# An earlier place for one ScalarE block, a split projection and fewer filler matmuls, in a one-core attention and expert layer

## The chip, the cores and the metric

The kernel runs on one core of a Trainium2 chip. The metric is the device time of one execution in microseconds (us). TensorE does the matmuls (the profile writes PE, and PEld for its weight loads), ScalarE is ACT, VectorE is DVE, GpSimd is POOL and SyncE is SP. The engines run their own instruction streams in order and meet only through semaphores.

## The reference

One layer over 1024 prompt tokens and one sample of 32 tokens, model width 1024, all in float32:

```
h = RMSNorm(x); z = h @ W_in -> qA, kA, vA, qB, kB, vB
mixer A: 8 query heads, 2 key heads, window of 128, sinks, rotary on 16 dims
mixer B: 8 heads, own chunk of 64 and 8 before it, bias by distance
x = x + W_out @ concat(RMSNorm_a(out_A), RMSNorm_b(out_B))
x = x + HierMoE(RMSNorm(x))     # top 1 of 4 groups, then top 2 of 8 experts
```

The expert stage is 32 gated experts of hidden width 256. The outputs are the new x and the newest keys and values of both mixers.

## The kernel before

The tokens stand in nine tiles of 128 rows: eight of the prompt and one of the sample. The sample's tile is the eighth in order (index `SAMPLE` = 7) and the last prompt tile is the ninth (`LAST` = 8). The program has four stages.

**Projection in.** z and the transposed queries and keys of all tiles, up to about 290 us of the span.

**Attention.** A loop over v, one step for a pair of heads, eight steps a tile, so 72 pairs and three steps to drain. Every engine has its own copy of that loop and the pairs are pipelined over the steps. In step v TensorE turns the probabilities of pair v-1, makes the scores of pair v+1, turns back the output of pair v-3 (`pair_back`, L1501, which needs ScalarE's copy `pair_out`, L776) and sums the values of pair v-2 (L1488). Between these it does pieces of the output projection of the tile before (L1569), of the router (L1522) and the transposes of finished rows (`turn_rows`, L1595 and L1506). In the first 14 steps there is no such work yet, and `keep_busy` (L1356) issues matmuls whose result nobody reads. ScalarE in step v: `pair_out(v - 3)`, `copy_pt` (L796), `turned_out` (L849), `probs` (the exponentials, L810), pieces, then the second `copy_pt` and `probs`, and pieces. VectorE adds the bias (L1110), copies, divides, and adds the residual (L1063).

**What follows a finished tile.** When the last pair of tile t is divided (`divide`, in step 8(t+1)+2 on VectorE), `squares_out(t)` (L822) on ScalarE squares its two halves with sums and takes the roots by Ln and Exp; `norm_out(t)` (L1055) on VectorE scales the rows in step 8(t+1)+3; TensorE turns them in step 8(t+1)+4. Later pieces do the output projection, the residual, its squares (L835), the second norm, and the router's logits.

**Tail and experts.** After the loop comes the last tile alone: `last_out` (L1640) is its output projection in two column halves, `positions` (L1646) sums the membership table `mb` of the first seven tiles over tokens with bfloat16 matmuls, and VectorE picks experts and slots. Then 24 steps of 128 gathered rows each run through the experts (L1701 and L1719). The 3 MB of an expert come over the SP queue into a ring of six. Experts 1 to 4 are loaded once attention is over, expert 5 once both halves of `last_out` are done (`s_op`), and each later one once the step that frees its place is done (L539).

What the later text needs of the code, on ScalarE and on TensorE:

```
if v % 8 == 3 and v >= 8:
    squares_out(v // 8 - 1)
...
last_out(0)
pe.wait_ge(s_mb, 1)
positions(0, EARLY).then_inc(s_cum, 1)
last_out(1)
keep_busy(17)
```

VectorE runs here, in this order: the choice for tiles 0 to 6 (which ends with `mb`), the first residual half, `weights`, `find_slots` (L1205 to L1197, waits for `s_cum`), the second residual half (L1063, waits for `s_op`), and from there everything up to the slot tables.

Of the kernel before, what the change touches and what calls it, by code (L numbers as in the profile page):

```python
# [28 lines left out]
KD = D // P  # L29
# [30 lines left out]
SAMPLE, LAST = NT - 2, NT - 1  # L60
# [49 lines left out]
def build(nc, d, o):  # L110
    ctx = ExitStack()
    with ctx:
        def sem(name):
            return ctx.enter_context(nc.semaphore(name))
# [149 lines left out]
        def bank(n, a=0, b=512):  # L264
            return ps[:, n * 512 + a:n * 512 + b]
# [67 lines left out]
        s_op = sem("out_projected")  # L333
# [126 lines left out]
        def pt_of(u):  # L460
            _, m, h = units[u]
            return (pt_a, pt_b)[m][:, h % 2]
# [8 lines left out]
        def pieces(do, u):  # L471

            for t in (u // 16 - 3, u // 16 - 2, u // 16 - 1):
                if 0 <= t < LAST:
                    do(t, u - 16 * (t + 1))
# [190 lines left out]
        def _(act):  # L666
# [5 lines left out]
            for c in range(5):  # L672
                a, n = CHUNK_AT[c], KD * CHUNK[c]
# [14 lines left out]
            def rstd(out, ms):  # L688

                chain.link(nc.scalar.activation(out, ms, ACT.Ln, bias=eps))  # L690
                return nc.scalar.activation(out, out, ACT.Exp, scale=-0.5)
# [76 lines left out]
            def pair_out(v):  # L768

                if not 0 <= v < NV:  # L770
                    return
                for x in s_pv:
                    act.wait_ge(x, v + 1)
                if v >= 2:
                    act.wait_ge(s_ob, v - 1)
                nc.scalar.activation(outt[:, v % 2], pv_ps, ACT.Copy).then_inc(s_ott, 1)  # L776

            def copy_pt(u):

                if not 0 <= u < NU:  # L780
                    return
                _, _, _, _, tiles, _ = unit_info(u)
                cut = (len(tiles) + 1) // 2
                act.wait_ge(s_pt, u + 1)
                rest = tiles[cut:]
                if not rest:
                    act.sem_inc(s_pta, 1)
                    return
                if u >= 4:
                    act.wait_ge(s_pv[u % 2], u // 2 - 1)  # L790
                c0 = 0
                full = [x for x in rest if x[2] == P]
                ins = None
                if full:
                    c0 = len(full) * P
                    ins = nc.scalar.activation(pt_of(u)[:, cut * P:cut * P + c0], bank(5, 0, c0), ACT.Copy)  # L796
                if len(full) < len(rest):
                    n = rest[-1][2]
                    ins = nc.scalar.activation(pt_of(u)[0:n, cut * P + c0:cut * P + c0 + P], bank(5, c0, c0 + P)[0:n], ACT.Copy)
                ins.then_inc(s_pta, 1)  # L800

            def probs(u):

                if u >= NU:
                    return
                t, m, h, segs, tiles, width = unit_info(u)
                act.wait_ge(s_sp, u + 1)
                c = stat_at(m, h)
                shift = negm[:, t % 2, c:c + 1]
                nc.scalar.activation(sp[:, u % 4, 0:width], sp[:, u % 4, 0:width], ACT.Exp, scale=-1.0,  # L810
                                     bias=shift, accum_out=psum_e[:, t % 2, c:c + 1]).then_inc(s_p, 1)
                if m == 0:
                    if t >= 1:
                        act.wait_ge(s_on, u // 2 - 7)
                    nc.scalar.activation(esink[:, h:h + 1], sinks[:, h:h + 1], ACT.Exp, bias=shift).then_inc(s_es, 1)

            def squares_out(t):
                act.wait_ge(s_on, 8 * (t + 1))
                if t >= 1:
                    act.wait_ge(s_og, 2 * t)  # L820
                for m in range(2):
                    ins = nc.scalar.activation(junk[:, 512 * m:512 * m + 512], row[:, t, 512 * m:512 * m + 512], ACT.Square,  # L822
                                               scale=512 ** -0.5, accum_out=sso[:, m:m + 1])
                chain.link(ins)
                rstd(rso, sso).then_inc(s_so, 1)
# [12 lines left out]
            def turned_out(v):  # L838

                turn = turn_of(v)  # L840
                if turn is None:
                    return
                kind, t, half = turn
                made, done = ((s_t1, s_ota), (s_t2, s_h2a))[kind]
                act.wait_ge(made, 2 * t + half + 1)
                if kind == 0 and half == 0 and t >= 2:
                    for r in range(2):
                        act.wait_ge(s_r[r], t - 1)
                nc.scalar.activation(turned[t % 2][:, 4 * half:4 * half + 4], bank(5).rearrange("p (g c) -> p g c", g=4),  # L849
                                     ACT.Copy).then_inc(done, 1)  # L850
# [3 lines left out]
            for v in range(NV + 3):  # L854
                pair_out(v - 3)
                copy_pt(2 * v - 2)
                turned_out(v)
                probs(2 * v + 2)
                if v % 8 == 3 and v >= 8:
                    squares_out(v // 8 - 1)  # L860
                pieces(act_pieces, 2 * v)
                copy_pt(2 * v - 1)
                probs(2 * v + 3)
                pieces(act_pieces, 2 * v + 1)
            def choice_exps(n):

                t0, t1 = ((0, EARLY), (EARLY, NT))[n]
                act.wait_ge(s_gx, n + 1)
                nc.scalar.activation(gex[:, t0:t1], gex[:, t0:t1], ACT.Exp).then_inc(s_gxe, 1)
# [4 lines left out]
                act.wait_ge(s_v12, n + 1)  # L874
                nc.scalar.activation(e12[:, t0:t1], e12[:, t0:t1], ACT.Exp).then_inc(s_v12e, 1)

            squares_out(LAST)
            act.wait_ge(s_t1, 2 * LAST + 1)
            for r in range(2):
                act.wait_ge(s_r[r], LAST - 1)  # L880
# [465 lines left out]
        def _(pe):  # L1346
# [6 lines left out]
            def keep_busy(n, b=2):  # L1353

                for _ in range(n):
                    mm(bank(b, 0, P), ident, ident, start=True, stop=True)  # L1356
# [251 lines left out]
            for v in range(NV + 3):  # L1608
                if v == 1:
                    pe.wait_ge(s_tea, 2 + 2 * NT)  # L1610
                    pe.wait_ge(s_tev, 2 + 2 * NT)
                transpose_probs(2 * v - 2)
                scores(v + 1)
                turn_rows(v)
                pieces(pe_pieces, 2 * v)
                pair_back(v - 3)
                rows_turned(v)
                transpose_probs(2 * v - 1)
                pieces(pe_pieces, 2 * v + 1)
                values(v - 2)  # L1620
                pieces(route_pieces, 2 * v)
                pieces(route_pieces, 2 * v + 1)
                if 1 <= v < FIRST_OUT:
                    keep_busy(14 if v == 11 else 5 - v // 4, 6)
            turn_logits(SAMPLE)
            keep_busy(16)
            pe.wait_ge(s_og, 2 * NT)
# [1 line left out]
            for half in range(2):  # L1629
                for c in range(4):  # L1630
                    k = 4 * half + c
                    ins = nc.tensor.transpose(bank(6 + half, c * P, c * P + P), row[:, LAST, k * P:k * P + P], ident)
# [2 lines left out]
            pe.wait_ge(s_ota, 2 * LAST + 1)  # L1635
            pe.wait_ge(s_otv, 1)

            def last_out(n):
                for c in range(KD):
                    ins = mm(bank(6 + n), turned[LAST % 2][:, c], w_out[:, c, 512 * n:512 * n + 512], start=(c == 0), stop=(c == KD - 1))  # L1640
                ins.then_inc(s_op, 1)

            def positions(t0, t1):
                for t in range(t0, t1):
# [1 line left out]
                        ins = mm(ps[:, t * NE:t * NE + NE], tri if s == t else ones, mb[:, s], start=(s == 0), stop=(s == t))  # L1646
                return ins

            last_out(0)
            pe.wait_ge(s_mb, 1)  # L1650
            positions(0, EARLY).then_inc(s_cum, 1)
            last_out(1)
            keep_busy(17)
            pe.wait_ge(s_h2, NT)
            for half in range(2):
# [12 lines left out]
            for s in range(NT):  # L1668
                ins = mm(ps[:, NT * NE:NT * NE + NE], ones, mb[:, s], start=(s == 0), stop=(s == NT - 1))
# [3 lines left out]
            for n in range(4):  # L1673
                ins = mm(bank(1, 0, 2 * NSTEP), late_row[:, n], late_block[:, n].rearrange("p a c -> p (a c)"),
                         start=False, stop=(n == 3))
# [56 lines left out]
            for s in range(NSTEP):  # L1732
# [11 lines left out]
                if s in (3, 4):  # L1744

                    pe.wait_ge(s_oin, s - 2)
                    for n in range(NT):
                        ins = mm(bank(7, 0, 2 * NOVER), over_row[:, n], over_block[:, n].rearrange("p a c -> p (a c)"),
                                 start=(s == 3 and n == 0), stop=(s == 4 and n == NT - 1))
# [5 lines left out]
            with pe.If(nov > 0):  # L1755
                with pe.Fori(0, NOVER) as i:
                    with pe.If(i < nov):
                        pe.wait_ge(v_g, i * 16 + 16)
                        for g in range(8):
                            ins = nc.tensor.transpose(bank(2 + g // 4, g % 4 * P, g % 4 * P + P), xg[:, 0, g * P:g * P + P], ident)  # L1760
# [4 lines left out]
                        for k in range(KD):  # L1765
                            ins = mm(bank(0), xgt[:, 0, k], ring[0][:, k * 512:(k + 1) * 512], start=(k == 0), stop=(k == KD - 1))
                        ins.then_inc(v_gu, 1)
                        pe.wait_ge(v_h, i + 1)
                        for f in range(2):
                            ins = nc.tensor.transpose(bank(4, f * P, f * P + P), hd[:, 0, f * P:f * P + P], ident)  # L1770
# [4 lines left out]
                        for f in range(2):  # L1775
                            for n in range(2):
                                a = 2 * KD * FF + f * D + n * 512
                                ins = mm(bank(5 + n), hdt[:, 0, f], ring[0][:, a:a + 512], start=(f == 0), stop=(f == 1))
# [100 lines left out]
```

## Time and profile before

| | us |
|---|---|
| median of 3 runs | 1012.1 |
| lowest and highest run | 1010.02, 1012.64 |
| the profiled execution, its time | 1008.8 |
| its span, first to last instruction | 1007.0 |
| TensorE busy in the span | 951.3 |
| VectorE busy | 376.1 |
| ScalarE busy | 318.7 |

The profiled execution took 1.8 us beyond its span and is 3.3 us under the median. Busy times of TensorE are modelled at their ends, since matmuls are pipelined; starts are recorded. In a row of the timeline the first number is the start in the span, the second the duration; "x4" is four instructions of a kind, of which a float32 matmul or transpose of the program can be two; what stands in brackets is the idle time of the engine just before, and the instruction that ended it.

### The profile page before, as it was taken

What the parts mean: (1) busy time and instruction counts of PE and PEld (TensorE: products, weight loads), DVE (VectorE), ACT (ScalarE), POOL (GpSimd) and SP (SyncE); (2) the same over time, 40 slices, a digit from 0 to 9 for tenths busy, and PEclk for the clock granted to TensorE, in tenths of its full rate; (3) what the DMA queues carried; (4) which work ended last, traced back from release to release, by engine and by line L of the source; (5) the groups of instructions that cost most, each with busy time, mean ns of one, the idle gap of its engine ahead of it and who ended that gap; (6) DMA issues with size and microseconds to landing.
All of it is one profiled execution on the core that took longest, in us unless ns stands there. A gap on an engine that the chain in (4) does not pass through costs nothing. (4 is left out here: it accounts for less than half of the span.)

```text
span 1007.0 us, 16231 instructions
## 1 busy us (share of the span) xinstructions
PE 951.3 (94%) x6113; PEld 483.2 (48%) x6113; DVE 376.1 (37%) x1087; ACT 318.7 (32%) x937; POOL 89.1 (9%) x72
## 2 busy tenths in 40 slices
PE   6999999999989999999999998898999999898994
PEld 3455554555457545565555554656444333333331
DVE  0342234323376455565555544564331111110110
ACT  1211222122346566556555545310111111110110
POOL 1000000000030000000000000001122222211111
PEclk9999999999999999999999998999999999999998
DMA  8500111011066010101101041594499999999973
GB/s 348 212 24 40 42 42 42 0 42 42 1 239 229 1 43 22 63 12 53 51 14 64 22 168 63 207 420 147 161 344 381 378 392 395 391 383 384 380 258 42
DMA packets 34439, 164.64 MB, mean 163 GB/s; under 512 B 7808, under 2 KB 9888, under 8 KB 20928
## 3 DMA queue, kind: packets, MB, share of 16 engines
q1 hardware_dynamic: 24192, 134.92, 33.8%
q0 software_dynamic: 6912, 17.32, 7.0%
q10 hardware_dynamic: 3264, 11.44, 2.8%
q8 instruction: 47, 0.77, 0.3%
q14 instruction: 24, 0.20, 0.1%
HBM read 147.10 MB, written 24.41 MB: 170 GB/s over the span
## 5 line engine op out<-in xcount | busy, mean ns | idle before, releaser
L1369 PE MATMUL ps<-arena 128*128 128x512 f32 (+1 forms) x640 | 251.8, 553 | 8.9 <-DMA arena<-in_w_in 8.9
L1369 PEld LDWEIGHTS ps<-arena 128*128 128x128 f32 x640 | 121.2, 190 | 134.4 <-issue 129.2
L1701 PE MATMUL ps<-arena 128*32 128x512 f32 x1536 | 173.7, 603 | 7.8 <-DMA arena<-in_wexp 7.0
L1569 PE MATMUL ps<-arena 128*128 128x512 f32 x224 | 114.7, 606 | 0.0
L810 ACT ACTIVATE arena<-arena 128x256 f32<-128x256 f32 (+6 forms) x144 | 83.8, 582 | 78.6 <-DVE arena L1110 77.1
L1701 PEld LDWEIGHTS ps<-arena 128*32 128x32 f32 x1536 | 51.4, 111 | 112.1 <-issue 108.3
L1110 DVE CUSTOM_DVE_ANT_0 arena<-ps,arena 128x256 f32<-128x256 f32 (+6 forms) x144 | 78.0, 543 | 29.6 <-PE ps L1456 29.1
L1719 PE MATMUL ps<-arena 128*32 128x512 f32 x768 | 87.2, 592 | 0.6 <-ACT arena L925 0.6
L1471 PE MATMUL ps<-arena 128*128 128x128 f32 (+1 forms) x400 | 71.0, 282 | 4.2 <-ACT arena L849 1.6
L1026 DVE COPY arena<-ps 128x128 f32<-128x128 f32 (+2 forms) x144 | 53.1, 368 | 57.3 <-PE ps L1471 56.8
L729 ACT ACTIVATE arena<-ps,arena 128x512 f32<-128x512 f32 (+1 forms) x36 | 24.8, 689 | 156.8 <-PE ps L1369 155.8
L1305 DVE SCALAR_TENSOR_TENSOR arena<-ps,arena 128x256 f32<-128x256 f32 x24 | 11.6, 485 | 167.7 <-ACT arena L917 167.7
L966 DVE TENSOR_TENSOR arena<-arena 128x640 f32<-128x640 f32 (+1 forms) x18 | 18.5, 1027 | 131.7 <-ACT arena L727 79.4
L1456 PE MATMUL ps<-arena 64*128 64x256 f32 (+4 forms) x384 | 61.9, 420 | 1.1 <-DVE arena L1110 1.1
L606 POOL DMA_INDIRECT arena<-h_rows,arena x24 | 26.1, 1086 | 415.8 <-DVE arena L1257 398.9
L917 ACT ACTIVATE arena<-ps 128x256 f32<-128x256 f32 x24 | 9.3, 386 | 169.3 <-PE ps L1701 169.3
L1488 PEld LDWEIGHTS ps<-arena 128*64 128x64 f32 (+1 forms) x800 | 42.5, 136 | 40.8 <-DVE arena L1026 21.2
L1488 PE MATMUL ps<-arena 128*64 128x128 f32 (+1 forms) x800 | 61.2, 283 | 0.6 <-ACT arena L849 0.6
L1471 PEld LDWEIGHTS ps<-arena 128*128 128x128 f32 (+1 forms) x400 | 44.1, 139 | 30.1 <-issue 18.0
L617 POOL DMA_INDIRECT out_y<-arena x24 | 38.0, 1582 | 225.0 <-issue 162.6
L1719 PEld LDWEIGHTS ps<-arena 128*32 128x32 f32 x768 | 26.7, 109 | 56.0 <-issue 53.6
L1356 PE MATMUL ps<-arena 128*128 128x128 f32 x340 | 43.6, 280 | 0.0
(170 smaller groups left out, 884.2 us busy)
## 6 DMA issues: line engine op xcount, KB each, us to landing
arena<-in_wexp SPq DMA_DIRECT2D x96, 1024.0 KB, 18.9
arena<-in_x SPq DMA_DIRECT2D x18, 512.0 KB, 4.4
arena<-in_w_in ACTq DMA_DIRECT2D x3, 2048.0 KB, 23.3
arena<-in_xT SPq DMA_DIRECT2D x9, 512.0 KB, 3.6
arena<-in_w_out SPq DMA_DIRECT2D x1, 4096.0 KB, 14.2
out_y<-arena SPq DMA_DIRECT2D x8, 512.0 KB, 3.1
h_rows<-arena SPq DMA_DIRECT2D x8, 512.0 KB, 2.9
arena<-in_bias SPq DMA_DIRECT2D x1, 2560.0 KB, 8.7
```

What stands on the lines that cost most here:

```text
L617: pool.indirect_dma_start(out=o["y"], out_offset=bass.IndirectOffsetOnAxis(ap=slot_token[:, s:s + 1], axis=0), in_=yb[:, (s + 2) % 3], in_ ...
L810: nc.scalar.activation(sp[:, u % 4, 0:width], sp[:, u % 4, 0:width], ACT.Exp, scale=-1.0, bias=shift, accum_out=psum_e[:, t % 2, c:c + 1]) ...
L1026: nc.vector.tensor_copy(pt_of(u)[:, 0:cut * P], bank(4, 0, cut * P)).then_inc(s_ptv, 1)
L1110: nc.vector.tensor_tensor_reduce(out=sp[:, u % 4, 0:width], in0=ps[:, at:at + width], in1=add, scale=-1.0, scalar=nsinks[:, h:h + 1] if m ...
L1356: mm(bank(b, 0, P), ident, ident, start=True, stop=True)
L1369: ins = mm(bank(Z_BANK[c], 0, CHUNK[c]), xt[:, j, k, :], w_in[:, a:a + CHUNK[c]], start=(k == 0), stop=(k == KD - 1))
L1456: ins = mm(ps[:, at:at + step], q, kt[:, col:col + step], start=True, stop=True)
L1471: ins = nc.tensor.transpose(dst[0:n], sp[:, u % 4, c:c + n], ident)
L1488: ins = mm(pv_ps[r * HD:(r + 1) * HD], kv, pt_of(2 * v + r)[0:n, i * P:i * P + P], start=(i == 0), stop=(i == len(tiles) - 1), tile_positi ...
L1569: ins = mm(bank(6), turned[t % 2][:, c], w_out[:, c, 512 * n:512 * n + 512], start=(c == 0), stop=(c == KD - 1))
L1701: ins = mm(bank(s % 2)[u:u + UNIT], xgt[:, s % 2, k, u:u + UNIT], ring[expert_of(s, q) % RING][:, k * 512:(k + 1) * 512], start=(k == 0), ...
L1719: ins = mm(bank(5 + n)[u:u + UNIT], hdt[:, s % 2, f, u:u + UNIT], ring[expert_of(s, q) % RING][:, a:a + 512], start=(f == 0), stop=(f == 1 ...
```

## The change

Three edits:

1. ScalarE's `squares_out(t)` moves from the middle of step 8(t+1)+3 to the end of step 8(t+1)+2. For the last tile, whose block stood behind the loop, that is the same place in ScalarE's order.
2. `last_out(1)` is cut in two. Its first four of eight contraction blocks are issued before the wait for `mb` and the sums of `positions`, the other four after them.
3. The filler matmuls in step 11, where the first tile's norm is made, go from 14 to 6.

```diff
                 probs(2 * v + 2)
-                if v % 8 == 3 and v >= 8:
-                    squares_out(v // 8 - 1)
                 pieces(act_pieces, 2 * v)
                 copy_pt(2 * v - 1)
                 probs(2 * v + 3)
                 pieces(act_pieces, 2 * v + 1)
+                if v % 8 == 2 and v >= 8:
+                    squares_out(v // 8 - 1)
...
-            squares_out(LAST)
             act.wait_ge(s_t1, 2 * LAST + 1)
...
-                    keep_busy(14 if v == 11 else 5 - v // 4, 6)
+                    keep_busy(6 if v == 11 else 5 - v // 4, 6)
...
-            def last_out(n):
-                for c in range(KD):
+            def last_out(n, c0=0, c1=KD):
+                for c in range(c0, c1):
                     ins = mm(bank(6 + n), turned[LAST % 2][:, c], w_out[:, c, 512 * n:512 * n + 512], start=(c == 0), stop=(c == KD - 1))
-                ins.then_inc(s_op, 1)
+                return ins
...
-            last_out(0)
+            last_out(0).then_inc(s_op, 1)
+            last_out(1, 0, 4)
             pe.wait_ge(s_mb, 1)
             positions(0, EARLY).then_inc(s_cum, 1)
-            last_out(1)
+            last_out(1, 4, KD).then_inc(s_op, 1)
             keep_busy(17)
```

## Rows read from the trace of the kernel before

**Rows 1.** Page, busy us (share of the span) and instructions.

```profile
PE 951.3 (94%) x6113; PEld 483.2 (48%) x6113; DVE 376.1 (37%) x1087; ACT 318.7 (32%) x937; POOL 89.1 (9%) x72
```

**Rows 2.** TensorE's waits in attention, 265 to 650 us: total, times, longest.

```profile
PE ps L1501 <- ACT arena L776: 5.5, 7, 1.1
...
PE ps L1595 <- ACT arena L796: 2.4, 2, 2.2
```

**Rows 3.** VectorE's waits in the same stretch: total, times, longest.

```profile
DVE arena L1055 <- ACT arena L691: 6.7, 8, 1.5
```

**Rows 4.** Timeline in step 51, where tile 5 is finished.

```profile
519.46 0.26 ACT L776 ACTIVATE arena<-ps 128x128 f32<-128x128 f32 x1
...
520.61 1.88 PE L1569 MATMUL ps<-arena 128*128 128x512 f32 x4
520.64 0.61 ACT L822 ACTIVATE arena<-arena 128x512 f32<-128x512 f32 x1
...
522.43 0.26 ACT L796 ACTIVATE arena<-ps 128x128 f32<-128x128 f32 x1
```

**Rows 5.** Timeline, end of one step and next: residual squares ahead of pair_out.

```profile
454.15 1.04 ACT L835 ACTIVATE arena<-arena 128x1024 f32<-128x1024 f32 x1
...
455.75 0.26 ACT L776 ACTIVATE arena<-ps 128x128 f32<-128x128 f32 x1
...
456.06 0.33 PE L1501 MATMUL ps<-arena 128*128 128x128 f32 x1 [0.96 <-ACT arena L776]
...
456.57 1.88 PE L1569 MATMUL ps<-arena 128*128 128x512 f32 x4
```

**Rows 6.** Timeline in steps 27 and 67: pair_out, and the projection piece.

```profile
392.03 0.26 ACT L776 ACTIVATE arena<-ps 128x128 f32<-128x128 f32 x1
...
393.44 1.88 PE L1569 MATMUL ps<-arena 128*128 128x512 f32 x4
...
603.64 0.26 ACT L776 ACTIVATE arena<-ps 128x128 f32<-128x128 f32 x1
...
605.67 1.88 PE L1569 MATMUL ps<-arena 128*128 128x512 f32 x4
```

**Rows 7.** Timeline in step 11, with the fillers (28 records).

```profile
320.90 0.26 ACT L776 ACTIVATE arena<-ps 128x128 f32<-128x128 f32 x1
...
322.10 0.66 PE L1488 MATMUL ps<-arena 128*64 128x128 f32 x8
...
322.69 3.39 PE L1356 MATMUL ps<-arena 128*128 128x128 f32 x28
...
325.92 0.38 PE L1471 MATMUL ps<-arena 128*128 128x128 f32 x2
```

**Rows 8.** Timeline of TensorE, then of VectorE, at the last projection.

```profile
651.30 7.11 PE L1640 MATMUL ps<-arena 128*128 128x512 f32 x16 [0.21 <-DVE arena L1227]
660.10 0.87 PE L1646 MATMUL ps<-arena 128*128 128x32 bf16 x28 [1.70 <-DVE arena L1171]
660.82 8.81 PE L1640 MATMUL ps<-arena 128*128 128x512 f32 x16
...
662.25 0.39 DVE L1205 TENSOR_TENSOR arena<-arena,ps 128x224 f32<-128x224 f32 x1
...
665.14 0.17 DVE L1197 CAST arena<-arena 128x14 f32<-128x14 int32 x1
669.74 0.69 DVE L1063 TENSOR_TENSOR arena<-ps,arena 128x512 f32<-128x512 f32 x1 [4.43 <-PE ps L1640]
```

**Rows 9.** Windows: stretch, length, busy of PE, PEld, DVE, ACT, POOL, clock, DMA.

```profile
453.00:458.00 5.00, 3.76 (x14) 1.59 (x13) 3.14 (x12) 3.66 (x12) 0.00 (x0) 1.00 0.17 69
...
662.00:664.00 2.00, 2.00 (x4) 0.90 (x3) 1.79 (x7) 0.00 (x0) 0.00 (x0) 0.50 1.01 418
```

**Rows 10.** Expert stage: TensorE's wait for weights, and the SP queue's for TensorE.

```profile
PE ps L1701 <- DMA arena<-in_wexp: 7.0, 3, 3.4
...
SPq L539 <- PE ps L1719: 246.3, 20, 48.4
```

## The prediction

> **What bounds the kernel now.** I read the page first. TensorE is busy 94% of the span, and no other engine is above 37% [rows 1]. The chain that ended last is no help here, since it holds only the final store. So I read TensorE's waits stage by stage, because what it waits for is what an edit elsewhere can lengthen or shorten. In attention it waits little. The largest entry is seven waits for ScalarE's copy of a pair's output, 5.5 us, and the next is a single wait of 2.2 us for a copy of probabilities [rows 2]. Attention is therefore paced by TensorE's own stream. An edit there counts only if it shortens that stream or makes it wait. In the expert stage TensorE waits 7.0 us for weights in three places, but the queue that loads them itself waited 246.3 us for TensorE's steps to free places in the ring [rows 10]. A shift of the first expert step thus moves loads and steps alike, and a microsecond won or lost before it is one at the end. The tail between the two is a chain that passes through the second residual half on VectorE, which waited 4.43 us for the last projection [rows 8].
>
> **Edit 1, the squares half a pair sooner.** It adds no instruction. It moves a block of ScalarE work of length 522.43 - 520.64 = 1.79 us [rows 4]. Where it stands now it costs TensorE nothing: it runs beside four projection records of 1.88 us, and TensorE has no wait there. VectorE's norm waits for the roots, 6.7 us in eight places [rows 3]. That wait ought to vanish, but TensorE turns the normed rows only a step later and shows no wait for them, so I count nothing for it. In its new place the block is queued ahead of the next step's `pair_out`, `copy_pt` and `probs`. `pair_out` is what TensorE's `pair_back` waits for, and after `pair_back` come the transposes and that very projection piece. The data for the squares is there: `probs` just before it waited for a bias sum that VectorE makes after the tile's last division. So the block adds its length to ScalarE's order and no wait.
>
> The trace of before already has a block of this kind in just that position. The squares of the residual stand at the end of a step, and from their start to `pair_out` they take 455.75 - 454.15 = 1.60 us. TensorE idles 0.96 us for it, and its projection piece starts 456.57 - 455.75 = 0.82 us after `pair_out` does [rows 5]. This gives the price in the new place: `pair_out` starts 1.79 us later than now, the projection piece 0.82 us after that.
>
> - Tile 5: 519.46 + 1.79 + 0.82 = 522.07 against 520.61 now, 1.46 us late [rows 4]. Tiles 3 and 4 have the same pattern and I give them the same.
> - Tile 2: 392.03 + 1.79 + 0.82 = 394.64 against 393.44, 1.20 us [rows 6]. Tile 1 I put halfway, 1.33 us.
> - The sample's tile 7: 603.64 + 1.79 + 0.82 = 606.25 against 605.67, 0.58 us [rows 6]. TensorE reaches `pair_back` later there, so more is covered. Tile 6's block falls among the sample's narrow scores, and I give it the same.
> - Tile 0, step 11: there is no projection piece, the value sums stand in its place: 320.90 + 1.79 + 0.82 = 323.51 against 322.10, 1.41 us [rows 7].
> - Tile 8: same place as now, nothing.
>
> Sum for tiles 1 to 7: 1.33 + 1.20 + 3 x 1.46 + 2 x 0.58 = 8.07 us. What is late next: VectorE's division of that pair and ScalarE's exponentials, each by about as much. They have slack within the step, since TensorE is late too and the projection piece of 1.88 us follows, under which ScalarE now has nothing extra. Bounds for one tile: nothing at all, if TensorE had work queued to fill the gap (rows 5 speak against it, it idled), and 1.79 us, the whole block.
>
> **Edit 3, fillers.** Fourteen fillers occupy 325.92 - 322.69 = 3.23 us, 0.231 us each [rows 7]. Eight fewer is 1.85 us. With the stall of 1.41 us ahead of them, step 12 begins 0.44 us earlier than now. The fillers cover the time until the turned rows are ready; the norm is not sooner than now, because VectorE's division before it is late by the stall, but TensorE's turn of the rows comes after another step's transposes and scores. Bounds: 1.85 us gained with no stall, and 1.41 us lost if the removed fillers only become idle time. I take -0.44.
>
> **Edit 2, the split projection.** Now TensorE ends the first half, idles 1.70 us for `mb`, does the sums in 0.87 us, and takes 8.81 us for the second half where the first took 7.11 [rows 8]. The granted clock explains the difference: it was 0.50 of full, 1.2 in place of 2.4 GHz, in the middle of the second half [rows 9]. In the new order four blocks, 7.11 / 2 = 3.56 us, follow the first half at once. They end near 651.30 + 7.11 + 3.56 = 661.97, after `mb` was there (the sums could start at 660.10). So the idle 1.70 us goes. If the clock fell because of that idle time, 8.81 - 7.11 = 1.70 us goes with it, 3.40 us in all. The price is that the sums end near 661.97 + 0.87 = 662.84, and `find_slots`, which started at 662.25 without a wait, starts about 0.6 us later and ends at 665.31 + 0.6 = 665.9. The second residual half now starts at 669.74 and would at 669.74 - 3.40 = 666.34, still after that. So the gain is the whole 3.40 us, and the norm, the router and the slot tables all follow. Expert 5's load is issued sooner on the SP queue, behind experts that are still landing, and no one waits for it yet. Bounds: 1.70 us if the low clock stays, 3.40 if it goes.
>
> The Trainium skill, TensorE: Matmul & The Clock Gate, section "Why this matters for your kernels", ties a fall of the clock in mid-kernel to idle gaps of TensorE longer than the one of 1.70 us. By that rule the gap would not be the cause and the low stretch might stay; the row shows the fall right behind the gap, and no run here tells yet. That is the second rival.
>
> **Sum.** +8.07 - 0.44 - 3.40 = +4.2 us, on the profiled execution 1008.8 + 4.2 = 1013.0 (a span near 1011.2). Against the median of the runs shown, 3.3 us higher, that is 1012.1 + 4.2 = 1016.3.
>
> **Rivals.**
> - *Faster: the stall is absorbed.* If attention were paced by the loop through VectorE and ScalarE, TensorE's wait for `pair_out` would be repaid within the tile, and the norm no longer waiting 0.76 us or so a tile would help. Then edit 1 costs nothing, edit 3 gives 1.85 and edit 2 gives 3.40: -5.3 us, 1006.8. It decides for faster once the stalls average under 0.3 us a tile. For it: VectorE is relieved of 6.7 us of waits [rows 3]. Against: those 5.5 us of the same wait [rows 2] and TensorE's few other waits. Chance 0.14.
> - *The clock stays low in the second half.* Edit 2 gives 1.70: +5.9 us, 1018.0. For it the rule above, against it the place of the fall. Chance 0.12.
> - *The new stalls bring the clock down.* The existing stall of 0.96 us left the clock at 1.00 [rows 9], but the new ones are some 0.2 us longer each and one stands beside the thinned fillers. Each fall costs about the 1.70 us of rows 8; two or three make it +7.6 to +9.3, near 1020.5. Chance 0.12.
> - *The forecast's own case,* +1.5 to +7 us, 1013.6 to 1019.1. Its width comes from the stall a tile (1.0 to 1.8), the fillers and where the clock's falls land. Chance 0.62.
>
> **How the numbers follow.** The time is that of the likeliest case, 1016.3. The range takes in both slow rivals and most of the way to the fast one: 1009 to 1021. A measurement of this kernel tells a difference from none at about 0.3%, 3.0 us. Faster by more than that is nearly all of the fast rival, 0.13. Within it are the low end of my own case and what is left of the rival, 0.25. Slower takes the rest, 0.62.
>
> **What the profile after would show.** Edit 1 right: in each tile, squares directly ahead of `pair_out`, TensorE idle about 1.1 us for it at L1501, and the total of that wait up from 5.5 to some 12 us; no wait of L1055 for the roots. Wrong: L1501 starts as soon after the scores as now. Edit 3 right: step 12's transposes start about as now, within half a microsecond. Edit 2 right: no idle time at L1646, both pieces of the projection at full clock, the second residual half some 3.4 us nearer to the end of attention. What would make the forecast wrong: stalls that are repaid later in the tile, or a fall of the clock that moves instead of going away.

## The result and the profile after

The changed kernel took 1015.98 us in the median of its 10 runs (1012.96 to 1018.03), the kernel before 1010.22 us in 10 (1008.84 to 1013.98). The ratio is 1.005, with a 95% interval of 1.0038 to 1.0063, so the change costs 5.1 us (3.8 to 6.4). The forecast was 4.2 us slower and a time of 1016.3.

The profiled execution has a span of 1013.6 us, 6.6 more than before. The waits of TensorE in the same stretch as in [rows 2] say where most of it is (total, times, longest):

```profile
PE ps L1500 <- ACT arena L776: 12.8, 15, 1.4
PE ps L1409 <- DVE arena L992: 2.5, 1, 2.5
PE ps L1594 <- ACT arena L796: 2.4, 2, 2.2
```

The wait of `pair_back` for `pair_out` went from 5.5 us in 7 places to 12.8 in 15. The other two rows are as before: the trace of before has 2.5 us once and 2.4 us twice in these places. (Line numbers past the edit are one lower in this kernel.) The timeline of the step in which tile 5 is finished, which answers to [rows 4]:

```profile
526.45 1.13 PE L1568 MATMUL ps<-arena 128*128 128x512 f32 x2
526.60 0.61 ACT L822 ACTIVATE arena<-arena 128x512 f32<-128x512 f32 x1
...
528.39 0.26 ACT L776 ACTIVATE arena<-ps 128x128 f32<-128x128 f32 x1
...
528.70 0.33 PE L1500 MATMUL ps<-arena 128*128 128x128 f32 x1 [1.12 <-ACT arena L776]
...
529.21 1.88 PE L1568 MATMUL ps<-arena 128*128 128x512 f32 x4
...
530.31 1.41 DVE L1054 SCALAR_TENSOR_TENSOR arena<-arena 128x512 f32<-128x512 f32 x2
```

The squares now stand ahead of `pair_out` and take 528.39 - 526.60 = 1.79 us. TensorE's projection piece follows `pair_out` by 0.82 us, as in [rows 5]. VectorE's norm no longer waits for the roots [rows 3], and nobody gained by it.

Seven more of the new idle times of TensorE in its own timeline, and for comparison an old one:

```profile
324.66 0.33 PE L1500 MATMUL ps<-arena 128*128 128x128 f32 x1 [1.31 <-ACT arena L776]
...
357.53 0.33 PE L1500 MATMUL ps<-arena 128*128 128x128 f32 x1 [1.03 <-ACT arena L776]
...
396.87 0.33 PE L1500 MATMUL ps<-arena 128*128 128x128 f32 x1 [0.86 <-ACT arena L776]
417.54 0.33 PE L1500 MATMUL ps<-arena 128*128 128x128 f32 x1 [1.12 <-ACT arena L776]
439.55 0.33 PE L1500 MATMUL ps<-arena 128*128 128x128 f32 x1 [1.40 <-ACT arena L776]
...
484.12 0.33 PE L1500 MATMUL ps<-arena 128*128 128x128 f32 x1 [1.12 <-ACT arena L776]
...
572.67 0.33 PE L1500 MATMUL ps<-arena 128*128 128x128 f32 x1 [0.22 <-ACT arena L776]
...
615.03 0.33 PE L1500 MATMUL ps<-arena 128*128 128x128 f32 x1 [0.23 <-ACT arena L776]
```

With tile 5's 1.12 the new ones sum to 7.29 us; the row at 417.54 is an old one. The idle times are less than the delay, because the profile counts them only from the modelled end of the matmuls ahead. Starts are recorded, so the delay of a tile is read better from the distance between two starts, that of the projection piece just ahead of L1500 and that of the piece behind it. In tile 5 it was 520.61 - 519.32 = 1.29 us and is 529.21 - 526.45 = 2.76 us, so 1.47 us more:

| tile | forecast, us late | before | after | measured, us late |
|---|---|---|---|---|
| 1 | 1.33 | 1.30 | 2.65 | 1.35 |
| 2 | 1.20 | 1.29 | 2.49 | 1.20 |
| 3 | 1.46 | 1.29 | 3.03 | 1.74 |
| 4 | 1.46 | 1.29 | 2.76 | 1.47 |
| 5 | 1.46 | 1.29 | 2.76 | 1.47 |
| 6 | 0.58 | 1.29 | 1.83 | 0.54 |
| 7 | 0.58 | 1.29 | 1.86 | 0.57 |

They sum to 8.34 us for a forecast of 8.07. Tile 3 is the one that is off: there `pair_out` starts 439.21 - 437.17 = 2.04 us after the squares and not 1.79, with a short idle time ahead of it that waits for nothing the profile shows:

```profile
437.17 0.61 ACT L822 ACTIVATE arena<-arena 128x512 f32<-128x512 f32 x1
...
439.21 0.28 ACT L776 ACTIVATE arena<-ps 128x128 f32<-128x128 f32 x1 [0.16 <-issue]
```

Last, TensorE at the last projection, against [rows 8]:

```profile
660.98 10.54 PE L1639 MATMUL ps<-arena 128*128 128x512 f32 x24 [0.21 <-DVE arena L1226]
671.35 0.85 PE L1645 MATMUL ps<-arena 128*128 128x32 bf16 x28
672.05 3.68 PE L1639 MATMUL ps<-arena 128*128 128x512 f32 x8
```

There is no idle time and no slow half: 32 records in 10.54 + 3.68 us, where they took 7.11 + 8.81 around an idle 1.70. On VectorE the second residual half follows:

```profile
675.84 0.69 DVE L1062 TENSOR_TENSOR arena<-ps,arena 128x512 f32<-128x512 f32 x1 [0.48 <-PE ps L1639]
```

It starts 675.84 - 660.98 = 14.86 us after the first record of `last_out`, where it was 669.74 - 651.30 = 18.44.

Cut at four marks that both traces have (`pair_back` of step 8, ahead of every edit, transposes in step 12 that start 1.34 us behind the turn of the rows, the first record of `last_out`, the first of the experts), the two spans compare like this:

| stretch | before | after | difference |
|---|---|---|---|
| to L1501 in step 8 (313.44, 315.10) | 313.44 | 315.10 | +1.66 |
| to the transposes in step 12 (328.21, 329.57) | 14.77 | 14.47 | -0.30 |
| to `last_out` (651.30, 660.98) | 323.09 | 331.41 | +8.32 |
| to the experts (698.35, 704.52) | 47.05 | 43.54 | -3.51 |
| to the end (1007.0, 1013.6) | 308.65 | 309.08 | +0.43 |

The first row lies ahead of every edit. In it the trace after has the clock at 0.86 on average between 288 and 300 us, where before it was 1.00. Ahead of that place TensorE idles 2.5 us in both. Of the eleven profiled kernels, with the same code there, seven show the fall and four don't, so it belongs to the single execution. The other four rows sum to +4.94, close to the 5.1 that the repeated runs give. In the third row both traces have the same fall of the clock (6.8 us at half clock, from 617 us before and from 627 us after), so it cancels.

### The profile page after: what moved, and what is told of

Read it like the earlier page. It is cut to its first block and busy times, and to the rows that moved or that the text cites. A ratio compares the mean times of both kernels' runs of the same rounds, so it can differ in the third digit from the quotient of the medians.

```text
span 1013.6 us, 16199 instructions
## 1 busy us (share of the span) xinstructions
PE 951.1 (94%) x6097; PEld 481.1 (47%) x6097; DVE 375.6 (37%) x1087; ACT 318.6 (31%) x937; POOL 89.1 (9%) x72
## 5 line engine op out<-in xcount | busy, mean ns | idle before, releaser
L1304 DVE SCALAR_TENSOR_TENSOR arena<-ps,arena 128x256 f32<-128x256 f32 x24 | 11.6, 485 | 168.0 <-ACT arena L916 168.0
```

## The experiments

Differences are the ratio to the kernel before times 1010 us, with its interval. Every kernel is compared with runs of the kernel before taken beside it.

### The squares alone

The kernel before with edit 1 and nothing else:

```diff
-                if v % 8 == 3 and v >= 8:
-                    squares_out(v // 8 - 1)
...
+                if v % 8 == 2 and v >= 8:
+                    squares_out(v // 8 - 1)
...
-            squares_out(LAST)
```

> Only the move of the squares and roots (edit 1) on the kernel before, with its 14 fillers and its unsplit projection. Theory (the block sits ahead of pair_out and TensorE waits for it): 8.07 us for tiles 1 to 7 and 1.41 us for tile 0, so +9.5 us against before, and the wait of L1501 for ScalarE's L776 goes from 5.5 to about 13 us. Rival (the stall is repaid within the tile): within 1 us of before.

Measured: 1020.23 us, ratio 1.0095 (1.0075 to 1.0115), +9.6 us (7.6 to 11.6). The waits:

```profile
PE ps L1500 <- ACT arena L776: 12.8, 15, 1.4
```

The wait of 12.8 us is that of the changed kernel, for a forecast of about 13, and the sum of 9.5 holds. The stretch from step 12 to `last_out` is 8.57 us longer than before, no less than the 8.07 of the stalls, so nothing of them is repaid. From L1501 in step 8 to step 12's transposes it is 330.00 - 313.72 = 16.28 us against 14.77 before: tile 0's stall is 1.51 us, for a forecast of 1.41.

### The split projection alone

The kernel before with edit 2 and nothing else:

```diff
-            last_out(0)
+            last_out(0).then_inc(s_op, 1)
+            last_out(1, 0, 4)
             pe.wait_ge(s_mb, 1)
             positions(0, EARLY).then_inc(s_cum, 1)
-            last_out(1)
+            last_out(1, 4, KD).then_inc(s_op, 1)
```

> Only the split last projection (edit 2) on the kernel before. Theory (idle gap and low clock both go): -3.4 us, both pieces at full clock, no wait at L1646. Rival (the low clock stays): -1.7 us.

Measured: 1007.4 us, ratio 0.997 (0.9956 to 0.9984), -3.0 us (1.6 to 4.4). TensorE's timeline:

```profile
653.19 10.54 PE L1640 MATMUL ps<-arena 128*128 128x512 f32 x24 [0.21 <-DVE arena L1227]
663.57 0.85 PE L1646 MATMUL ps<-arena 128*128 128x32 bf16 x28
664.27 3.68 PE L1640 MATMUL ps<-arena 128*128 128x512 f32 x8
```

The trace is as the theory has it. The time agrees with 3.4 but its interval reaches down to the rival's 1.7, so the repeated runs alone don't decide; the kernel with the gap filled, below, bears on the clock alone.

### The fillers alone

```diff
-                    keep_busy(14 if v == 11 else 5 - v // 4, 6)
+                    keep_busy(6 if v == 11 else 5 - v // 4, 6)
```

> Only the fillers of step 11 from 14 to 6 (edit 3) on the kernel before, with the squares in their old place. Theory (the fillers were longer than what they wait for, but by less than 1.85 us): with 6 fillers TensorE comes to step 12 at about 324.1 us and the copy of the probabilities, queued behind the squares, ends at about 325.0 against transposes at 325.9 now; so between -0.4 and -0.9 us, and an idle time of about 1 us at the transposes of step 12. Rival (all eight are pure cost): -1.85 us. Either is under what the times can tell; the trace decides it by the distance from step 11 to step 12.

Measured: 1010.41 us, ratio 0.9995 (0.9978 to 1.0012), no difference. TensorE in steps 11 and 12:

```profile
324.70 1.60 PE L1356 MATMUL ps<-arena 128*128 128x128 f32 x12
327.15 0.41 PE L1471 MATMUL ps<-arena 128*128 128x128 f32 x2 [0.85 <-ACT arena L796]
327.49 0.70 PE L1456 MATMUL ps<-arena 64*128 64x256 f32 x4
328.44 0.63 PE L1595 MATMUL ps<-arena 128*128 128x128 f32 x4 [0.24 <-DVE arena L1055]
```

The time that the fillers gave up came back as idle time, 0.85 us for the copy of the probabilities and 0.24 for the normed rows. The squares stand ahead of that copy, from 324.96 to 326.75 us, as they did before. From the fillers' start to the turn of the rows it is 3.74 us, before it was 326.87 - 322.69 = 4.18: a gain of 0.44. So the squares in their old place do hold up a copy that TensorE needs in this step, and the fourteen fillers only hid it.

### The gap filled, not removed

```diff
             last_out(0)
+            keep_busy(7)
             pe.wait_ge(s_mb, 1)
```

> The kernel before with 7 filler matmuls between last_out(0) and the wait for the membership table, nothing else: the sums start no sooner, but TensorE is no longer idle for 1.70 us. Theory (the idle gap brought the clock down): the second half of the projection takes 7.1 us in place of 8.8 and the time falls by 1.7 us. Rival (the fall comes from something else, the small sums or the grid of the clock): the second half still takes about 8.8 us and the time doesn't move.

Measured: 1009.31 us, ratio 0.9986 (0.9976 to 0.9997), -1.4 us (0.3 to 2.4). TensorE:

```profile
651.77 7.11 PE L1640 MATMUL ps<-arena 128*128 128x512 f32 x16 [0.21 <-DVE arena L1227]
660.59 0.87 PE L1646 MATMUL ps<-arena 128*128 128x32 bf16 x28 [0.15 <-DVE arena L1171]
661.31 7.11 PE L1640 MATMUL ps<-arena 128*128 128x512 f32 x16
```

The sums start no sooner, 8.82 us after the projection's first record where it was 8.80, and yet the second half takes 7.11 in place of 8.81 us. This one trace doesn't prove the idle time to be the cause, since two kernels below keep the 1.70 us of idle time and have no slow half either. Taken together, the eleven profiled kernels say more. With the idle time the second half was slow in four of six (before, the squares alone, the fillers alone, the doubled block); without it, filled or removed, the part behind the sums ran at full clock in five of five. The repeated runs agree: 1.4 us, with 0 outside the interval.

### The change without the squares

Edits 2 and 3 as shown above, and edit 1 taken back in the changed kernel:

```diff
+                if v % 8 == 3 and v >= 8:
+                    squares_out(v // 8 - 1)
...
-                if v % 8 == 2 and v >= 8:
-                    squares_out(v // 8 - 1)
```

> The changed kernel with edit 1 taken back: split projection and 6 fillers, squares in their old place. Theory (edit 1 alone makes the change slower): -3.4 of the split and -0.4 of the fillers, -3.8 us against before. Rival (the fillers or the split cost something once together): -2 us or less.

Measured: 1006.07 us, ratio 0.9963 (0.9947 to 0.9978), -3.7 us (2.2 to 5.4), for 3.8 expected. Edit 1 alone turns the gain into a loss.

The trace has one thing that no other has. In step 12, behind the thinned fillers and TensorE's idle times of 0.84, 0.25 and 0.58 us, the clock fell to half (windows: stretch, length, busy of PE, PEld, DVE, ACT, POOL, clock, DMA):

```profile
326.55 0.41 PE L1471 MATMUL ps<-arena 128*128 128x128 f32 x2 [0.84 <-ACT arena L796]
327.84 0.63 PE L1595 MATMUL ps<-arena 128*128 128x128 f32 x4 [0.25 <-DVE arena L1055]
329.15 0.69 PE L1471 MATMUL ps<-arena 128*128 128x128 f32 x2 [0.58 <-ACT arena L849]
...
329.20:332.40 3.20, 3.20 (x16) 2.21 (x16) 0.83 (x4) 1.43 (x6) 0.00 (x0) 0.50 0.00 0
```

Of the four profiled kernels with 6 fillers one shows this fall, of the seven with 14 none. It cost 1.7 us. If it came once in four executions (an estimate from these four), it would take back the whole 0.44 us that edit 3 gains without the stall.

### The squares behind pair_out

The kernel before with the block behind `pair_out`, one instruction later than in edit 1:

```diff
                 pair_out(v - 3)
+                if v % 8 == 3 and v >= 8:
+                    squares_out(v // 8 - 1)
                 copy_pt(2 * v - 2)
                 turned_out(v)
                 probs(2 * v + 2)
-                if v % 8 == 3 and v >= 8:
-                    squares_out(v // 8 - 1)
```

> Edit 1 alone, but with the block of squares one instruction later: behind pair_out of step 8k+3 and ahead of its copy_pt. Tells whether it is pair_out itself that is too dear to delay, or the whole head of the step. Theory: TensorE's transposes right behind pair_back need copy_pt, which ends 1.79 us later than now, so the wait moves from L776 to L796 and costs about the same, 1.3 us a tile and 9 to 10 us in all. Rival (only pair_back is urgent): under 2 us slower than before.

Measured: 1020.16 us, ratio 1.0089 (1.0066 to 1.0112), +9.0 us (6.7 to 11.3). The waits:

```profile
PE ps L1471 <- ACT arena L796: 7.6, 7, 1.3
PE ps L1501 <- ACT arena L776: 5.5, 7, 1.1
```

The same loss under another name. `pair_out` is back at 5.5 us and the transposes now wait 7.6 us for the copy. The whole head of ScalarE's step is urgent, not one instruction of it.

### The block doubled

Edit 1 with its two squares done twice, one pair after the other, so ScalarE does more work than the reference needs:

```diff
-                for m in range(2):
-                    ins = nc.scalar.activation(...)
-                chain.link(ins)
+                for _ in range(2):
+                    for m in range(2):
+                        ins = nc.scalar.activation(...)
+                    chain.link(ins)
```

> Edit 1 alone with its two squares done twice, one pair after the other; the output is the same. The block is about 1.5 us longer. Theory (TensorE waits out all of the block that is not covered): each of the eight stalls grows by the whole 1.5 us, so some 12 us on top of the single block, about +21 us against before, and where the idle time is then over 2 us the clock may fall too, up to 1.7 us or more each, so +21 to +34. The two stalls in the sample's tiles grow by as much as the others, from 0.2 us to some 1.7. Rival (a loop through the other engines, repaid in part): less than half of the 12 us.

Measured: 1038.12 us, ratio 1.0275 (1.0245 to 1.0306), +27.8 us (24.7 to 30.9). The waits of TensorE, and its timeline at tile 5:

```profile
PE ps L1501 <- ACT arena L776: 23.5, 15, 2.7
```

```profile
541.18 0.33 PE L1501 MATMUL ps<-arena 128*128 128x128 f32 x1 [2.49 <-ACT arena L776]
...
541.85 3.41 PE L1569 MATMUL ps<-arena 128*128 128x512 f32 x4
```

The wait grew by 10.7 us over the single block. Tile 5's went from 1.12 to 2.49 us, by 1.37, and the sample's first from 0.22 to 1.58, by 1.36. The block itself is 3.15 us long there in place of 1.79, 1.36 us more. So no part of a longer block is repaid. The projection piece behind it took 3.41 in place of 1.88 us, since the clock had fallen. That happened behind four of the six new idle times over 2 us; the 2.67 us of tile 0 and the 2.23 us of tile 2 brought no fall. A fifth fall in this trace came behind an old and much shorter one:

```profile
565.08 0.33 PE L1501 MATMUL ps<-arena 128*128 128x128 f32 x1 [1.03 <-ACT arena L776]
...
565.75 3.41 PE L1569 MATMUL ps<-arena 128*128 128x512 f32 x4
```

The kernel is 18.2 us slower than the one with the single block (27.8 - 9.6). The waits are 10.7 of it. The clock is most of the rest: each of the five falls was 3.4 us at half clock, 1.7 us lost, 8.5 in all, while the fall ahead of `last_out`, which the kernel with the single block has too, was 3.4 us long here in place of 6.8 and cost 1.7 us less. That is 10.7 + 8.5 - 1.7 = 17.5 us.

### The other block of this kind, moved the other way

`last_out` and `squares_out` as in the kernel before; the residual's squares, which caused the old waits of [rows 5], go to the middle of the next step, and the second norm half a step later as well:

```diff
-dict(adds=(17, 24), squares=25, norm=26, ...)
+dict(adds=(17, 24), squares=26, norm=27, ...)
-dict(adds=(19, 26), squares=27, norm=28, ...)
+dict(adds=(19, 26), squares=28, norm=29, ...)
-dict(adds=(20, 28), squares=29, norm=30, ...)
+dict(adds=(20, 28), squares=30, norm=31, ...)
...
```

> The kernel before, with the squares of the residual (L835), which stand at the end of a step ahead of pair_out for tiles 2 to 6 and their like, put half a step later, into the place where the squares of the attention output stood, and the second norm on VectorE half a step later too. The theory run the other way: the block is as long, but under the projection piece it should cost nothing. Theory: the wait of L1501 for L776 falls from 5.5 us to under 0.5, the single 2.2 us wait ahead of L1595 and the clock's fall behind it go, in all 6.5 to 11 us faster. Rival (the norm, now half a step later, keeps TensorE's turn of its rows waiting): as much is lost again at L1506, no change.

Measured: 1002.78 us, ratio 0.9914 (0.9893 to 0.9935), -8.7 us (6.6 to 10.8). All engines around a moved block:

```profile
412.93 0.27 PE L1501 MATMUL ps<-arena 128*128 128x128 f32 x1
...
413.26 1.88 PE L1569 MATMUL ps<-arena 128*128 128x512 f32 x4
413.30 1.05 ACT L835 ACTIVATE arena<-arena 128x1024 f32<-128x1024 f32 x1
...
414.90 0.26 ACT L796 ACTIVATE arena<-ps 128x128 f32<-128x128 f32 x1
...
415.07 1.10 PE L1488 MATMUL ps<-arena 128*64 128x128 f32 x16
```

The block runs beside the projection piece, and nobody waits. Among TensorE's waits one of the seven for L776 is left, in step 8, which has no such block, and 0.8 of the 2.4 us for the copy:

```profile
PE ps L1595 <- ACT arena L796: 0.8, 2, 0.6
...
PE ps L1501 <- ACT arena L776: 0.2, 1, 0.2
```

The clock's fall behind the single wait of 2.2 us is gone too, as expected. A row of the timeline and a window of the trace of before:

```profile
617.50 1.12 PE L1595 MATMUL ps<-arena 128*128 128x128 f32 x4 [2.19 <-ACT arena L796]
...
617.50:624.00 6.50, 6.02 (x29) 2.32 (x31) 2.06 (x7) 2.53 (x9) 0.00 (x0) 0.50 0.45 161
```

With the block moved the whole stretch is at full clock:

```profile
600.00:640.00 40.00, 35.23 (x312) 23.61 (x311) 20.84 (x59) 21.89 (x65) 0.00 (x0) 1.00 0.31 119
```

All nine profiled kernels with that wait have a fall behind it, of 3.4 or 6.8 us at half clock; the two without it, this one and the next, have none. The waits give 5.3 + 1.6 us and the clock 1.7 to 3.4, so 8.6 to 10.3 us for the 8.7 measured.

### The best version

Edits 2 and 3 and the moved residual squares, with the attention squares in their old place.

> The split projection and the 6 fillers of the change, the squares of the attention output left where they were, and the residual's squares moved to the middle of the next step. Theory: the parts add up, -3.4 of the split, -0.4 of the fillers and 6.5 to 11 of the residual squares, so 10 to 15 us faster than before. Rival (the parts share a gain): no more than the larger one, some 7 us.

Measured: 997.17 us (995.56 to 998.74), ratio 0.9866 (0.9845 to 0.9887), -13.5 us (11.4 to 15.7). The parts add up, 3.7 of the two edits and 8.7 of the residual squares being 12.4. It is faster than both kernels. In its trace the part behind the sums runs at full clock, but 15 us later, among narrow matmuls and fillers with no idle time over 0.31 us in the 10 us ahead, the clock falls:

```profile
662.00:666.00 4.00, 3.88 (x39) 3.50 (x34) 2.52 (x14) 0.21 (x1) 0.00 (x0) 1.00 1.02 425
666.50:669.50 3.00, 3.00 (x16) 3.00 (x16) 2.59 (x13) 0.00 (x0) 0.00 (x0) 0.50 1.03 433
```

From `last_out` to the experts this execution takes 45.20 us, where the one of the changed kernel takes 43.54. The prediction had named a fall that moves instead of going away as a sign against it. No other of the four profiled kernels with the split shows one here, and no run tells whether this is the same fall come later or another.

## Why the prediction was right

**What bounds the kernel.** The stalls of attention came out at the end one for one. The expert stage moved by only 0.43 us while its start moved by 6.2; TensorE's wait for weights there went from 7.0 to 7.4 us. One reading in this part is off without harm: behind the 5.5 us the next entry of the waits is a single 2.5 us for VectorE (L1410, at the end of the first stage), and the 2.2 us, part of 2.4, come after it.

**Edit 1.** The forecast was 8.07 us for tiles 1 to 7, the stretch from step 12 to `last_out` grew by 8.32, and by 8.57 in the kernel with edit 1 alone. Tile by tile the forecast holds within 0.04 us but for tile 3, whose block was 0.25 us longer. Tile 0's 1.41 was 1.51 in the kernel with edit 1 alone. The price was read from a block of the same kind in the same position of the trace of before, and its 0.82 us from `pair_out` to the projection piece stood unchanged in the trace after. Two kernels show the mechanism: a longer block lengthens the stall by all of its length, and a block one instruction later moves the wait and keeps its size. The fast rival, a stall repaid through the loop, is out. That the old place costs TensorE nothing holds for tiles 1 to 7; in step 11 it was so only as long as fourteen fillers stood there.

**Edit 3.** The forecast for steps 11 and 12 together was -0.44 and the trace has -0.30. Its cause was as written: beside the stall, eight fillers are worth what they last, 16.28 - 14.47 = 1.81 us for 1.85. Without the stall they are worth 0.44, which the repeated runs can't show, and in one of four executions with 6 fillers the clock fell behind them.

**Edit 2.** The forecast was 3.40, the trace shows 3.51. The idle half of it is shown by the split. The clock's half is right for the execution that was profiled, but the forecast took it for every execution. If the fall comes in four of six, as in the six profiled kernels with the idle time, filling the gap is worth 4/6 x 1.70 = 1.1 us on average and the split 1.70 + 1.1 = 2.8 us (an estimate from few executions); measured were 1.4 (0.3 to 2.4) and 3.0 (1.6 to 4.4). The second rival, a low clock that stays, is out for this place: none of the four profiled kernels with the split has it behind the sums. The Trainium skill, TensorE: Matmul & The Clock Gate, section "Why this matters for your kernels", warns of longer gaps than this one. The rows here differ: falls came behind 1.70 us in four of six profiled kernels, and once behind 1.03 us.

**The rival of new falls of the clock** did not come: no new stall of the changed kernel was followed by a slow piece. In its ten runs the granted clock was 0.988 to 0.991 on average, no lower than the 0.984 to 0.992 of 28 runs of the kernel before. New falls did come in the kernel with the doubled block, whose idle times are up to twice as long. The fall in step 12 of the kernel without edit 1 shows that the thinned fillers, which this rival named, are a risk of their own.

**What was mis-sized.** Nothing by much: the four terms of the trace sum to +4.94 for the forecast's 4.2, 0.7 more, of which 0.43 is the expert stage, put at zero, and 0.25 the stalls of tiles 1 to 7, which is tile 3's longer block. That the time came out within 0.4 us of 1016.3 is in part luck, since the forecast stood on a median of 1012.1 and the ten runs give 1010.2.

**What stays open.** Why the same wait lowers the clock in one execution and not in another. The kernel with the residual squares moved and the one with the block behind `pair_out` idle 1.70 us ahead of the sums like the kernel before, and their second half took 7.11 and 7.12 us. No run isolates what differs, so the clock's half of edit 2 is worth 1.70 us where the fall comes, and nothing where it doesn't. The length of the idle time alone doesn't decide: the 2.19 us at 617 us was followed by a fall in the nine profiled kernels that have it, the 2.5 us at 290 us in seven of eleven, and one fall came with no idle time over 0.31 us in the 10 us ahead.

## What to carry to other kernels

An instruction that its engine has time for is not free at every place in that engine's order: ask who waits for the instruction queued next behind it. In this pipelined loop the head of a step, whose results another engine needs at once, was the dearest place tried, and the place beside the other engine's longest piece was nearly free. If the trace already has a block of the same kind in the place in question, its stall is the price of the move, and it is also a gain to be had the other way: here 8.7 us, part of it the clock's fall behind the longest of the old waits.

## What was not expected of the hardware

The idle 1.70 us ahead of the sums was followed by half the clock in four of the profiled kernels (8.81 us for the projection's second half) and by full clock in two (7.11 and 7.12), with the same instructions around it. The one with the residual squares moved is one of the two: its profiled execution took 998.02 us where the median of its runs is 1002.78, so a gain of a few microseconds should not be read from one profile. The spread goes with the clock: of its six runs the two at 998 us had a granted clock of 0.991 and 0.993 on average, the four at 1002.6 to 1003.8 us one of 0.985 to 0.988.
